# First input group in two pieces on ScalarE's DMA queue, its weights in two halves on SyncE's

**Profiler page.** The page is one execution under the profiler, slowest core; times in us unless marked ns, Lnnn a source line. Parts: engine busy times, 40 slices in busy tenths (PEclk is TensorE's granted clock), DMA queues, the critical chain, the costliest instruction groups (busy, mean ns, idle before and its releaser), DMA issues.

```text
span 393.5 us, 6849 instructions; the slowest of 8 cores (387.4 to 393.5 us)
## 1 busy us (share of the span) xinstructions
PE 365.3 (93%) x2873; PEld 340.8 (87%) x2873; DVE 203.1 (52%) x501; ACT 146.4 (37%) x257; POOL 14.7 (4%) x22
## 2 busy tenths in 40 slices
PE   1999999999999999999668999999999999999991
PEld 1889998998998998598457899899999999999990
DVE  2699777193597294641635337743423423423335
ACT  2595534867934856441624642300000000000032
POOL 0000000000000000001071000000000000000002
PEclk9999999999999999999869999999999999999997
DMA  7992025002200503550999638778888788730001
GB/s 165 306 333 96 11 100 215 2 0 108 107 2 9 188 19 108 215 213 24 301 323 342 221 132 308 291 230 254 267 283 268 246 289 264 245 136 0 2 7 60
DMA packets 14790, 65.82 MB, mean 167 GB/s; under 512 B 1936, under 2 KB 3732, under 8 KB 9768
## 3 DMA queue, kind: packets, MB, share of 16 engines
q1 hardware_dynamic: 14760, 65.38, 49.8%
HBM read 63.88 MB, written 1.50 MB: 166 GB/s over the span
## 4 chain that ended last, share of the span: by engine, by line
PE 86%; ACT 3%; DVE 3%; issue 3%; DMA 3%; SPq 1%; POOL 1%; DVEq 0%; POOLq 0%
PE PS L1630 23%; PE PS L1278 16%; PE PS L1291 12%; PE PS L1638 12%; PE PS L1337 4%; PE PS L1544 4%; PE PS L1521 3%; DMA x_in<-in_x 3%; PE PS L1260 2%; PE PS L1441 2%; PE PS L1489 1%; PE PS L1403 1%; PE PS L1351 1%; PE PS L1459 1%; ACT sq L544 1%
## 5 line engine op out<-in xcount | busy, mean ns | idle before, releaser
L1630 PE MATMUL PS<-x_g,direct 128*128 128x144 f32 (+1 forms) x496 | 63.9, 286 | 0.0
L1630 PEld LDWEIGHTS PS<-x_g,direct 128*128 128x128 f32 x496 | 62.3, 189 | 0.1
L763 ACT ACTIVATE conv<-conv 128x146 f32<-128x146 f32 x24 | 7.9, 327 | 121.4 <-DVE conv L1223 121.4
L1638 PE MATMUL PS<-f,dn 128*128 128x144 f32 x384 | 50.7, 286 | 0.9 <-DVE f L1230 0.9
L1638 PEld LDWEIGHTS PS<-f,dn 128*128 128x128 f32 x384 | 48.5, 190 | 1.1 <-issue 1.1
L1217 DVE TENSOR_TENSOR gate_pad<-PS,inverse 128x130 f32<-128x130 f32 x23 | 6.7, 293 | 71.8 <-PE PS L1630 71.8
L1630 PE MATMUL PS<-x_g,raw 128*128 128x146 f32 (+1 forms) x256 | 32.9, 286 | 0.0
L1630 PEld LDWEIGHTS PS<-x_g,raw 128*128 128x128 f32 x256 | 32.2, 189 | 0.0
L630 ACT ACTIVATE gate_r<-PS,par 64x348 f32<-64x348 f32 x24 | 13.2, 548 | 30.2 <-PE PS L1260 30.0
L1278 PEld LDWEIGHTS PS<-h_lo,w_hi 128*128 128x128 f32 x128 | 20.9, 188 | 1.6 <-issue 1.6
L1278 PE MATMUL PS<-h_lo,w_hi 128*128 128x384 f32 (+1 forms) x128 | 22.3, 328 | 0.0
(11 more groups left out here) (216 smaller groups left out, 578.7 us busy)
## 6 DMA issues: line engine op xcount, KB each, us to landing
direct<-in_wup SPq DMA_DIRECT2D x16, 1024.0 KB, 6.4
dn<-in_wdn SPq DMA_DIRECT2D x24, 512.0 KB, 5.8
raw<-in_win SPq DMA_DIRECT2D x8, 1024.0 KB, 6.1
raw<-in_wup SPq DMA_DIRECT2D x8, 1024.0 KB, 5.8
raw<-in_wo SPq DMA_DIRECT2D x2, 1024.0 KB, 8.3
cum_all<-cum_dram SPq DMA_DIRECT2D x1, 2048.0 KB, 8.9
direct<-in_wo SPq DMA_DIRECT2D x2, 1024.0 KB, 14.7
x_in<-in_x SPq DMA_DIRECT2D x4, 384.0 KB, 9.1
```

Of the source, the lines that this page charges most:

```text
L763: act.activation(conv[j % 3][:, :], conv[j % 3][:, :], ACT.Gelu_apprx_tanh).then_inc(gelu_ready, 1)
L1630: last = pe.matmul(ps[:, side * N:N + side * NY], w[:, side, k, :], x1_g[:, k, cols], start=j > 0 and side == 0 and k == 0, stop=k == KD - ...
L1638: last = pe.matmul(down_of(d), dn[j % DOWN_RING][:, d * P:(d + 1) * P], f[j % 3][:, :], start=j == 0 and d % 3 == 0, stop=j == FT - 1, ski ...
```

**Starting point.**

| what | before |
|---|---|
| median of 3 runs | 395.46 us (395.0 to 395.76) |
| the profiled execution's own time | 395.25 us |
| its span, slowest core (all cores) | 393.5 us (387.4 to 393.5) |
| PE busy | 365.3 us, 93% |
| DVE busy | 203.1 us, 52% |
| ACT busy | 146.4 us, 37% |
| PE busy tenths, 40 slices of 9.8 us | `1999999999999999999668999999999999999991` |
| chain that ended last, by engine | PE 86%; ACT 3%; DVE 3%; issue 3%; DMA 3%; SPq 1%; POOL 1% |
| four of TensorE's matmuls of 384 columns, from 19.61 us | 0.86 us together |
| x loads of group 0 | 4 of 384.0 KB, median 9.1 us from issue to landing |

**Reference program.**

```python
def rms_norm(x, g):
    xf = x.astype(jnp.float32)
    y = xf * lax.rsqrt(jnp.mean(xf * xf, axis=-1, keepdims=True) + RMS_EPS)
    return (y * g.astype(jnp.float32)).astype(x.dtype)
...
h = rms_norm(x, norm_g[0])
qa, ka, va, fa, xb, yb, qc, kc, vc = jnp.split(h @ w_in, split_points, axis=-1)
```

**Modification.** Group 0 of x is loaded in 2 pieces of 768 KB (4 tiles each) in place of 4 of 384 KB, and ScalarE issues them, before anything else it does; SyncE no longer does. The x01 weights are loaded in 2 halves of 512 KB in place of 4 parts of 256 KB, by SyncE still, after `par` and directly followed by group 1 of x. The splits of the weights and the passes of TensorE follow the two parts: it does 24 matmuls for each.

```diff
--- before.py
+++ after.py
@@ -90,8 +90,8 @@
 Y01 = UNITS.index("y01")
 LAST_OUT = {u: max(n for n, o in enumerate(OUTS) if UNIT_OF.get(o) == u) for u in range(len(UNITS)) if u != Y01}
 NIN, NSPLIT = len(UNITS), len(SPLIT)
-X_PARTS = (4, 2, 2)
-W0_PARTS = 4
+X_PARTS = (2, 2, 2)
+W0_PARTS = 2
 LOAD_ORDER = [UNITS.index(name) for name in ("fv", "fk", "y23", "fq", "bk", "bq", "bv")]
 UNIT_OF_SPLIT = [UNITS.index(name) for name in SPLIT]
 NWO = 4
@@ -366,7 +366,8 @@
                     cols = slice(KD * c0 + part * size, KD * c0 + (part + 1) * size)
                     if g == 0:
                         load_w0(part)
-                    sp.dma_start(x_in[:, cols], i["x"][:, cols]).then_inc(x_loaded[g][part], 16)
+                    else:
+                        sp.dma_start(x_in[:, cols], i["x"][:, cols]).then_inc(x_loaded[g][part], 16)
 
             def load_in(u):
                 if u >= 2:
@@ -526,6 +527,10 @@
                 c = next(dummies)
                 act.activation(stat[:, c:c + 1], eps, function)
 
+            size = KD * GROUPS[0][1] // X_PARTS[0]
+            for part in range(X_PARTS[0]):
+                cols = slice(part * size, (part + 1) * size)
+                act.dma_start(x_in[:, cols], i["x"][:, cols]).then_inc(x_loaded[0][part], 16)
             act.wait_ge(eps_ready, 1)
 
             def high(g, part):
@@ -556,7 +561,7 @@
 
             load_table(ACT.Sqrt)
             act.wait_ge(par_loaded, 16)
-            for part in range(4):
+            for part in range(X_PARTS[0]):
                 high(0, part)
             squares(0, 0)
             squares(0, 1)
@@ -883,7 +888,7 @@
             dve.tensor_tensor(stat[:, G12:G12 + KD], par[:, G0 + KD:G0 + 2 * KD], par[:, G0 + 2 * KD:G0 + 3 * KD], ALU.mult)\
                .then_inc(g12_ready, 1)
             low(0, 0)
-            for part in range(1, 4):
+            for part in range(1, W0_PARTS):
                 split_first(part)
                 low(0, part)
             sum_half(0, 0)
```

**Predicted.** The prediction took TensorE to bound the kernel from its first matmul up to the attention. A later start costs 1.6 us and vanished losses gain 2.0, so 0.4 us faster: 395.1 us, range 393.8 to 396.7.

**Outcome.** Change in run time: +0.72%.

With the change the kernel took 398.3 us (median, 397.65 to 399.26) where the kernel before, beside it, took 395.32 us. The ratio is 1.0072, 95% interval 1.0053 to 1.0091; by the ratio that is 2.85 us more. Executions in which the cores of a die were slowed down (up to 447 us) stand outside all ratios and single times here, though the medians may hold them.

What follows compares the result with a forecast made beforehand.

Steps and rivals of the forecast that it cites:

- the gain behind the first matmul: After its first matmul TensorE would no longer lose time to waits and ScalarE's pace: 2.0 us gained.
- three losses: TensorE: 0.85 us waiting for the third part, 0.69 before group 1, about 0.43 in group 1's first eight matmuls.
- the start reaches the end: What TensorE loses or gains in the first 22 us should reach the kernel's end almost undiminished.
- when the first piece would land: At the start, 1.5 MB moved puts the first piece at about 9.1 us, first matmul at 9.9: 1.6 us lost.
- the forecast 14.5 us: Second half of group 0's x, on its own queue, should land near 14.5 us instead of 16.72, early enough for TensorE.
- The strongest way to a slower end: Group 1 of x slows ScalarE's queue; TensorE starts group 1 about 1.3 us late: 396.7 us; slower by over 0.2%: 0.28.

**Why the prediction was wrong.**

The prediction summed two terms: 1.6 us lost because TensorE starts later, 2.0 us won because it no longer waits after its start, together 395.1 us. It gave 393.8 to 396.7; measured were 398.3 us, 1.0072 of before.

**What was right: the gain behind the first matmul, its size in part by luck.** The prediction said that three losses (0.85, 0.69 and 0.43 us, read from core 7) would vanish, and they did. Averaged over the cores, the stretch from the first matmul to the last pass of group 2 went from 27.76 us (7.94 to 35.70) to 25.73 us (13.09 to 38.82): 2.03 us won. On core 1 TensorE ran 14.97 us on end after its first matmul. But the 2.0 us were core 7's, and there the stretch shrank by 2.70 us (28.39 to 25.69), on core 1 by 1.80 (27.34 to 25.54): that core 7's three losses equal the mean gain is chance. The sum left out, for one, that the matmuls right after a wait were slower (four in 1.10 us on core 7 at 15.89 us, where 0.86 is usual).

**What was right: that the start reaches the end.** The last pass of group 2 begins 3.12 us later on average, and the kernel took 2.85 us more. With x issued only once par (114 KB of parameters, the first load of SyncE) was in, the same place moved by 5.9 us and the time by 6.5 (396 us times 0.0164).

**The step that failed: when the first piece would land.** The prediction took the first piece of x and of the weights as complete once 1.5 MB had moved, 768 KB of x, 512 KB of weights, par and a little more, and so at about 9.1 us (its windows give 9.0), with the first matmul at 9.9. On core 1 the first matmul came at 14.52 us, on average at 13.09 where it had been at 7.94, so that this term was 5.1 us and not 1.6. The x piece did come on time (7.71 us on average); the weight half was there only at 12.34. By 10 us core 1 had moved 1.87 MB, more than the 1.5, and still had not the half that TensorE waited for. (The second x piece came earlier than the forecast 14.5 us, its first use at 12.8 on average.) The sum treated two queues as if they carried their bytes in the order of need. ScalarE's queue held both x pieces, and the second, useless until the first weights are there, went along with those weights packet for packet: from 7.5 to 10 us 55 packets and 0.34 MB of x to 51 packets and 0.18 MB of SyncE's queue. An estimate from these counts: par and the weight half are 256 packets and 0.64 MB, and as many packets of x are 1.57 MB, so that 2.2 MB and not 1.5 move first. The Trainium skill, in DMA: Bandwidth & Descriptors, section Issuing engines are not separate DMA queues, says that DMAs of all issuers run on the same 16 engines and interleave; this trace agrees (55 packets beside 51).

A second part of the same step is the last share of the load. The sum took the weight half as landed when its bytes had moved, but its 16 shares landed on core 1 from 9.6 to 13.7 us, and SyncE's queue had moved 1.21 MB there by 12.5 us, with par and the half being 0.64. Averaged over the cores, as many weight packets as the first load has had ended at 10.29 us and the load was complete at 12.24; with the kernel before these are 5.27 and 5.90, with halves on one queue 6.74 and 7.22. So of the 6.3 us by which the first weights were later, some 5.0 are bytes (1.5 of them already there with halves on one queue) and 1.3 the last share. Why one share falls so far behind no run shows.

**The main cause of the slowdown: the second x piece on a queue of its own, beside the weights that TensorE waits for.** With that piece put behind the weight halves on SyncE's queue and every piece size kept, the kernel took 1.001 of before (0.9988 to 1.0032) in place of 1.0072 (1.0053 to 1.0091), and 2.3 of the 3.1 us of delay at the last pass of group 2 were gone. With halves, the first weights were used at 7.32 us with no x piece on ScalarE's queue, at 9.93 with one and at 12.34 with two.

**Two halves that are harmless apart.** Halving everything on one queue gave 1.0001 of before: there a first weight half lands early, the x piece follows it, and TensorE waits for the later of the two until 10.84 us. The second queue with the four small parts gave 1.0006: there the first weight part is used 2.8 us later than before, at 8.82 us, and TensorE starts at 9.30. With both, the first weights come 4.6 us after the first x piece (12.34 against 7.71 us), and TensorE has nothing to do in between. In these two kernels and in the one with the second x piece put behind, the last pass of group 2 is 0.8 to 0.9 us later than before by the trace; their times differ from before by less than their intervals, so that this rest is seen in the traces only.

**The strongest way to a slower end named the wrong rival.** As the way to a slower end the prediction feared that group 1 of x, issued right behind the weights, would take half of the engines from ScalarE's queue, with the first piece near 10.5 us and 396.7 us in all. It was the reverse: ScalarE's queue held up SyncE's. Something like it was seen only where x was issued after par: then x and group 1 of x shared the engines (62 packets and 74 from 10 to 12.5 us on core 5), x came at 15.34 us, and the kernel took 1.0164 of before.

**What to carry to other kernels.**

When the first work of an engine needs two loads, what counts is when the later one lands. By the packet counts here, what a second issuing queue holds goes level with what is urgent on the first. Give the second queue only what is needed as soon as the first queue's head, and put the rest behind the urgent loads on the same queue. Add up what each queue sends until the awaited load is through, not the bytes that the engine needs, and leave room for the last of its 16 shares.

**What the runs showed that I had not expected.**

- A small load in front of a queue is dear beside a queue of large rows: on core 1 par (114 KB) took 2.0 us to land with one queue and 4.8 us beside ScalarE's, and the weights stand behind it.
- A queue that starts late doesn't get its share at once. With x issued from 2.91 to 4.92 us behind two queued weight halves, its queue has no packet on record on core 5 from 5 to 7.5 us (93 of the other queue), at most two on any core, and about half of them from 10 to 12.5 us. The Trainium skill, in DMA: Bandwidth & Descriptors, section Queues, rings and completion order, says that each DMA engine goes in turns between the queues it has work for. The rows agree where both queues had long been issued (74 packets and 62, and 51 and 55); from 5 to 7.5 us there was no turn of ScalarE's queue, though its issues were over at 4.92 us. Whether the engines had its work by then no run here shows.
